# An mLSTM loop on one Trainium2 core: gate rows spread over the partitions by transfers through DRAM, and a second pair of PSUM banks

## The chip, the core and the metric

The kernel is one program on one core of a Trainium2 chip. TensorE (PE) multiplies and transposes into PSUM, which has eight banks of 128 x 512 fp32 numbers; VectorE (DVE), ScalarE (ACT) and GpSimd (POOL) work element by element; SyncE (SP) and ACT issue the transfers. Each engine has its own stream of instructions, and semaphores order them. The metric is the device time of one execution in microseconds, less is better. Before the change it is 3143.97 us, the median of three runs (3140.49 to 3146.07).

## What is computed

The reference is a chain of ten blocks on x (512 tokens of 1024 numbers). The first is a mixer whose left half is an mLSTM with four heads of 128, scanned in both directions; only that half is touched:

```python
L = 128; NC = S // L                      # 4 chunks of 128 tokens
b = jnp.cumsum(log_f per chunk, axis=-1)
D = jnp.where(upto, b[..., :, None] - b[..., None, :] + ai[..., None, :], -jnp.inf)
m_inter = b + m_in[..., None]
m = jnp.maximum(jnp.max(D, axis=-1), m_inter)
Smat = jnp.einsum('nhcld,nhcsd->nhcls', qc, kc) * jnp.exp(D - m[..., None])
s_inter = jnp.exp(m_inter - m)
num = (jnp.einsum('nhcls,nhcse->nhcle', Smat, vc)
       + s_inter[..., None] * jnp.einsum('nhcld,nhcde->nhcle', qc, C_in))
den = jnp.sum(Smat, axis=-1) + s_inter * jnp.einsum('nhcld,nhcd->nhcl', qc, n_in)
h = num / jnp.maximum(jnp.abs(den), jnp.exp(-m))[..., None]
```

C_in and n_in are the states ahead of each chunk, kv of the chunk before plus a decayed older state. The right half of the mixer is a neighbourhood attention, then come an output projection, a residual and a layer norm, and nine further blocks (cross attention, feed-forward, other mixers).

## The kernel before

All matrices of weights come as panels of 1 MB through three buffers (NB = 3): SP loads one (L2159), POOL splits it into a high and a low part (L2176, L2183; some high parts are ACT's, L588), PE multiplies with both (L467 to L469) and frees the buffer. The panels stand in one list for the whole program, so the loads and POOL run ahead into the next step until three buffers are full.

The first block is `stage_even` (L1007). Its input projection fills a_qk (queries and keys of four heads, transposed, channels on partitions), a_v (values with a column of ones), a_o and the operands of the attention. The gates of the four heads lie on partitions 0 to 3, as rows of 512 tokens: `rows[0:4, d, :]` is the running maximum of direction d and `rows[0:4, 2 + d, :]` the decay s_inter. ACT makes their exponentials in `row_exponentials` (L1079) behind the evacuation of the "o" job; PE then transposes gate rows into columns (L1304), which ACT copies to mcol (L1088), and the projection goes on.

At `phase_end` PE, ACT and DVE wait for each other. Then the loop runs: iteration j of eight is head h = j // 2 and direction d = j % 2.

- PE, `prepare(j)`: for d = 0 keys times queries of the head into bank 0 (L1319) and the transposed keys into bank 1 (L1322), after L1256 and L1102 of iteration j - 1 have read those banks. Then, once DVE has made the states of j - 1, two products with a one-hot matrix (one column of the identity repeated) copy row h of the gates to all 128 partitions: the maximum into bank 2 (L1328), the decay into bank 3 (L1329). Then kv, the product of scaled keys and values (L1333), into banks 4 and 5. PE's order is prepare(0), and for each j prepare(j + 1) and the numerators of j (L1347, L1349) into banks 6 and 7.
- ACT: scaled keys m_kp from bank 1 (L1102, four instructions), then the exponentials m_e (L1109, four).
- DVE: mtmp = mask - bank 2 (L1236), m_qs = queries x bank 3 (L1240), three steps of the state with kv and, as a scalar per partition, a column of bank 3 (L1246, L1249), m_e x bank 0 (L1256), then the outputs of j - 1 (L1212 to L1227), two more instructions for d = 1.

ACT also loads the bias tables rtab of the attention behind the loop, the first two ahead of the loop (L1092, L1093; L1028 is the transfer), the others during the attention. DVE adds a mask to a table (L1267) before its first use.

## Time and profile before

| | value |
|---|---|
| three runs, median (lowest, highest) | 3143.97 us (3140.49, 3146.07) |
| the profiled execution, its own time | 3149.86 us |
| its span, first to last instruction | 3147.8 us |
| PE busy (share of the span) | 2982.5 us (95%) |
| DVE, ACT, POOL busy | 896.7, 681.1, 1705.3 us |
| mean granted TensorE clock | 0.976 |

The page of the profile is read from the top: the busy time of each engine, the span in 40 slices, the transfers, the chain of work that ended last, and the costliest groups of instructions. "PE MATMUL PS<-a_row,par" is a matmul that writes PSUM and reads a_row and par.
### The profile page before, as it was taken

How to read it: one execution, taken by the hardware profiler on the slowest of the kernel's cores; microseconds unless marked ns; L12 is line 12 of the kernel's file. 1: busy time of each engine (PE TensorE's matmuls, PEld its weight loads, DVE VectorE, ACT ScalarE, POOL GpSimd, SP SyncE). 2: the span in 40 equal slices, each digit the busy share in tenths (PEclk: the TensorE clock that was granted, in tenths of full speed). 3: DMA queues.
4: the chain of work that ended last, by engine and by line, in shares of the span. 5: the costliest groups of instructions: out<-in, count | busy, mean ns of one | idle time of the engine just before them, and what ended most of it. 6: DMA issues, size and time to landing. Idle time of an engine off the chain costs nothing.

```text
span 3147.8 us, 35551 instructions
## 1 busy us (share of the span) xinstructions
PE 2982.5 (95%) x14824; PEld 2472.4 (79%) x14824; DVE 896.7 (28%) x1444; ACT 681.1 (22%) x1370; POOL 1705.3 (54%) x1449
## 2 busy tenths in 40 slices
PE   7898989999999989899999999799999998999998
PEld 6776878888887757788888888678888886788887
DVE  3535402301023185023110121733110147531102
ACT  1224412201011064122010130452010133321001
POOL 5540193566656511935666566635666565456663
PEclk9999999999999999999999999899999998899999
DMA  4221241323223201413322233002322232033322
GB/s 146 68 81 36 72 147 41 108 94 98 103 92 101 83 2 62 148 46 103 98 94 94 94 102 104 17 14 97 105 94 94 93 101 67 14 108 99 102 94 80
DMA packets 182496, 267.05 MB, mean 85 GB/s; under 512 B 6592, under 2 KB 145984, under 8 KB 182336
## 3 DMA queue, kind: packets, MB, share of 16 engines
q1 hardware_dynamic: 174240, 243.28, 23.5%
q10 hardware_dynamic: 8096, 21.49, 2.0%
q8 instruction: 117, 1.92, 0.3%
q14 instruction: 43, 0.35, 0.0%
HBM read 262.66 MB, written 2.10 MB: 84 GB/s over the span
## 4 chain that ended last, share of the span: by engine, by line
PE 79%; POOL 7%; DVE 7%; DMA 2%; ACT 2%; issue 1%; DVEq 0%; ACTq 0%; POOLq 0%
PE PS L467 23%; PE PS L468 23%; PE PS L469 23%; POOL wlo L2183 6%; PE PS L816 3%; PE PS L552 1%; PE PS L802 1%; PE PS L1356 1%; POOL whi L2176 1%; DVE nmx L1474 1%; PE PS L949 1%; DVE a_qk L1154 1%; ACT whi L588 1%; DVE d_a L1468 0%; PE PS L1869 0%
## 5 line engine op out<-in xcount | busy, mean ns | idle before, releaser
L2183 POOL TENSOR_TENSOR wlo<-raw,whi 128x512 fp32r<-128x512 f32 x920 | 1187.5, 1324 | 517.0 <-ACT whi L588 517.0
L467 PE MATMUL PS<-xT_hi,whi 128*128 128x512 f32 (+1 forms) x2304 | 852.2, 370 | 23.7 <-POOL wlo L2183 22.5
L469 PE MATMUL PS<-xT_hi,wlo 128*128 128x512 f32 (+1 forms) x2304 | 845.5, 367 | 0.0
L468 PE MATMUL PS<-xT_lo,whi 128*128 128x512 f32 (+1 forms) x2304 | 845.3, 367 | 0.0
L2176 POOL TENSOR_SCALAR whi<-raw 128x1024 fp32r<-128x1024 f32 x404 | 423.5, 1067 | 733.6 <-DMA raw<-ffn_w 227.5
L467 PEld LDWEIGHTS PS<-xT_hi,whi 128*128 128x128 f32 x2304 | 438.0, 190 | 100.4 <-POOL wlo L2183 13.6
L468 PEld LDWEIGHTS PS<-xT_lo,whi 128*128 128x128 f32 x2304 | 438.0, 190 | 71.6 <-issue 2.4
L469 PEld LDWEIGHTS PS<-xT_hi,wlo 128*128 128x128 f32 x2304 | 437.9, 190 | 70.1
L467 PE MATMUL PS<-whi,xT_hi 128*128 128x512 f32 x672 | 266.0, 396 | 25.8 <-ACT a_pre L1057 16.4
L992 DVE TENSOR_TENSOR htmp<-sil,PS 128x512 f32<-128x512 f32 x88 | 56.6, 684 | 803.4 <-ACT sil L977 803.4
L467 PE MATMUL PS<-whi,h_hi 128*128 128x512 f32 x704 | 274.9, 391 | 2.8 <-POOL wlo L2183 2.8
L469 PE MATMUL PS<-whi,h_lo 128*128 128x512 f32 x704 | 274.0, 389 | 0.0
L468 PE MATMUL PS<-wlo,h_hi 128*128 128x512 f32 x704 | 273.9, 389 | 0.0
L468 PE MATMUL PS<-wlo,xT_hi 128*128 128x512 f32 x672 | 263.2, 392 | 0.0
L469 PE MATMUL PS<-whi,xT_lo 128*128 128x512 f32 x672 | 263.0, 391 | 0.0
L977 ACT ACTIVATE sil<-PS 128x512 f32<-128x512 f32 x88 | 47.9, 596 | 813.0 <-PE PS L469 813.0
L690 DVE SCALAR_TENSOR_TENSOR x_row<-x_row,PS 128x1024 f32<-128x1024 f32 x40 | 48.8, 1221 | 564.3 <-PE PS L469 563.7
L467 PEld LDWEIGHTS PS<-whi,xT_hi 128*128 128x128 f32 x672 | 127.2, 189 | 57.2 <-ACT a_pre L1057 16.8
L467 PEld LDWEIGHTS PS<-whi,h_hi 128*128 128x128 f32 x704 | 132.1, 188 | 31.7 <-POOL wlo L2183 4.5
L469 PEld LDWEIGHTS PS<-whi,h_lo 128*128 128x128 f32 x704 | 132.2, 188 | 27.8
L468 PEld LDWEIGHTS PS<-wlo,h_hi 128*128 128x128 f32 x704 | 132.2, 188 | 26.9
L588 ACT ACTIVATE whi<-raw 128x1024 fp32r<-128x1024 f32 x56 | 56.1, 1052 | 448.9 <-DMA raw<-ffn_w_down 179.7
(361 smaller groups left out, 3164.5 us busy)
## 6 DMA issues: line engine op xcount, KB each, us to landing
raw<-ffn_w SPq DMA_DIRECT2D x66, 1024.0 KB, 5.0
raw<-ffn_w_gu SPq DMA_DIRECT2D x44, 1024.0 KB, 5.0
raw<-ffn_w_down SPq DMA_DIRECT2D x22, 1024.0 KB, 4.9
raw<-mem_wkv SPq DMA_DIRECT2D x16, 1024.0 KB, 5.2
raw<-even_w_in SPq DMA_DIRECT2D x14, 1024.0 KB, 5.3
raw<-ev_w_in SPq DMA_DIRECT2D x14, 1024.0 KB, 5.3
raw<-odd_w_in SPq DMA_DIRECT2D x12, 1024.0 KB, 5.1
raw<-od_w_in SPq DMA_DIRECT2D x10, 1024.0 KB, 5.1
```

Of the source, the lines that this page charges most:

```text
L467: pe.matmul(o, lhs[0], rhs[0], start=start, stop=False, skip_group_check=True)
L468: pe.matmul(o, lhs[0], rhs[1], start=False, stop=False, skip_group_check=True)
L469: return pe.matmul(o, lhs[1], rhs[0], start=False, stop=stop, skip_group_check=True)
L552: m = pe.transpose(PS[:, bank + b // 4, 128 * (b % 4):128 * (b % 4) + 128], src[:, 128 * b:128 * b + 128], ident)
L588: act.activation(whi[b][:, cs], raw[b][:, cs], ACT.Copy).then_inc(panel_hi_act, 1)
L690: step(dve.scalar_tensor_tensor(out=xt, in0=xt, scalar=ALPHA, in1=two_banks(t), op0=ALU.mult, op1=ALU.add, accum_out=zsum[:, t:t + 1]))
L802: m = pe.transpose(PS[:, A.ptb(u), 128 * k:128 * k + 128], A.p(u)[:, 128 * k:128 * k + 128], ident)
L816: m = pe.matmul(PS[:, A.ob(u), c0:c0 + dv], A.pt(u)[:, 128 * k:128 * k + 128], v, start=k == 0, stop=k == A.nk(u) - 1, skip_group_check=True)
L977: act.activation(sil[:, i % 2, :], PS[:, 2 * j.slot[0] + c, :], ACT.Silu).then_inc(sil_ready, 1)
L992: m = dve.tensor_tensor(htmp[:, i % 2, :], sil[:, i % 2, :], PS[:, 2 * j.slot[1] + c, :], ALU.mult)
L2176: pool.tensor_scalar(whi[b][:, cs], raw[b][:, cs], 1.0, 1.0, ALU.mult, ALU.mult).then_inc(panel_hi, 1)
L2183: m = pool.tensor_tensor(wlo[b][:, cs], raw[b][:, cs], whi[b][:, cs].bitcast(F32), ALU.subtract)
```

## The change

The gate rows take another way. Behind their exponentials ACT writes the four rows of each head to a DRAM tensor (`rows_dram`, 32 KB) and, once that has landed, reads two rows of an iteration (the maximum and the decay, each 512 numbers) back to all 128 partitions with one transfer of 512 KB (`broadcast_rows`). There are five homes for such a pair: m_rb01 (two, in the place of a_pre and wg, which rtab shares later) and m_rb234 (three, in the free part of area X). The pairs of iterations 0 and 1 are loaded during the projection, those of 2, 3 and 4 ahead of the loop, those of 5, 6 and 7 behind ACT's exponentials of iterations 2, 3 and 4. DVE reads the pair from SBUF in L1236, L1240 and L1249; the products L1328 and L1329 and their semaphore are gone. Banks 2 and 3 are then free, and keys times queries and the transposed keys use banks 0 and 1 for even heads and 2 and 3 for odd ones, so PE's wait ahead of L1319 is for iteration j - 3 in place of j - 1, and there is none for the second head. Since rtab lies where m_rb01 is, the first two bias tables are loaded at the end of ACT's loop. m_mrow moves to a place beside the gate rows.

```diff
--- before.py
+++ after.py
@@ -156,7 +156,6 @@
         wg_lo = w("wg_lo", [P, 828], F32R)
         mcol = w("mcol", [P, 3, 2, NT, 4])
         winmask = w("winmask", [P, 64])
-        m_mrow = w("m_mrow", [P, 2, 8])
         pre_at = w.off
         a_pre = w("a_pre", [P, 2, S + 4])
         wg = w("wg", [P, 8, 100])
@@ -165,10 +164,14 @@
         g_rows = w("g_rows", [P, 4, S])
         g_abs = w("g_abs", [P, 2, S])
         g_tmp = w("g_tmp", [P, S])
+        m_mrow = w("m_mrow", [P, 2, 8])
         g_min = a_row[0:4, 0:2, 512:1024]
         rows = a_row[:, :, 512:1024]
         w = Area("W", pre_at)
         rtab = w("rtab", [P, 2, 16, 64])
+
+        w = Area("W", pre_at)
+        m_rb01 = w("m_rb01", [P, 2, 2, S])
 
         w = Area("X")
         m_state = w("m_state", [P, NT, 129])
@@ -180,6 +183,7 @@
         m_qs = w("m_qs", [P, S])
         m_kp = w("m_kp", [P, S])
         m_out = w("m_out", [P, S])
+        m_rb234 = w("m_rb234", [P, 3, 2, S])
         w = Area("X")
         n_add = w("n_add", [P, 2, 512])
         n_p = w("n_p", [P, 3, 512])
@@ -1009,7 +1013,7 @@
                       lambda u: n_p[:, u % 3, :], lambda u: n_pt[:, u % 2, :], lambda u: u >= 8 * NT - NT)
             A.groups = NT
             names = ["gate_sum", "gate_rows", "gate_abs", "gate_ln", "wg_cut", "pre_ready", "conv_ready", "k_silu",
-                     "row_exp_in", "row_exps", "cols_psum", "cols_ready", "m_kq", "m_bcast", "m_kv",
+                     "row_exp_in", "row_exps", "cols_psum", "cols_ready", "rows_out", "m_kq", "m_kv",
                      "m_num", "m_arg", "m_qsi", "m_st", "m_sm", "m_kps", "m_exp", "m_out", "ones_ready"]
             G = {n: S_(n) for n in names}
             chunk = lambda c: slice(128 * c, 128 * c + 128)
@@ -1022,6 +1026,14 @@
             e_of = lambda j: m_e if j % 2 == 0 else m_e2
             qs_of = lambda j: m_qs if j % 2 == 0 else m_qs2
             state_of = lambda j: m_state if j % 2 == 0 else m_state2
+            kq_bank = lambda h: 2 * (h % 2)
+            row_home = [*(m_rb01[:, i] for i in range(2)), *(m_rb234[:, i] for i in range(3))]
+            rows_dram = nc.dram_tensor("mlstm_rows", (4, 4, S), F32).ap()
+            rb = lambda j: row_home[j % 5]
+
+            def broadcast_rows(act, j):
+                h, d = j // 2, j % 2
+                act.dma_start(rb(j), rows_dram[h, d:4:2, :].partition_broadcast(P)).then_inc(S_(f"rows_in{j % 5}"), 16)
 
             def load_table(act, h):
 
@@ -1084,13 +1096,18 @@
                     act.activation(rows[0:4, 2:4, :], rows[0:4, 2:4, :], ACT.Exp)
                     act.activation(g_rows[0:4, 2:4, :], g_rows[0:4, 2:4, :], ACT.Exp, scale=-1.0)
                     act.activation(g_abs[0:4, :, :], g_abs[0:4, :, :], ACT.Exp).then_inc(G["row_exps"], 1)
+                    act.wait_ge(G["row_exps"], 1)
+                    act.dma_start(rows_dram, rows[0:4, :, :]).then_inc(G["rows_out"], 16)
                     act.wait_ge(G["cols_psum"], 1)
                     act.activation(mcol[:, :, :, :, :].rearrange("p a b c d -> p (a b c d)"), PS[:, 7, 0:96], ACT.Copy)\
                         .then_inc(G["cols_ready"], 1)
+                    act.wait_ge(G["rows_out"], 16)
+                    for n in range(2):
+                        broadcast_rows(act, n)
                 evacuations(act, "act", jobs, evac, row_exponentials)
                 phase_end(act, "act")
-                load_table(act, 0)
-                load_table(act, 1)
+                for n in range(2, 5):
+                    broadcast_rows(act, n)
                 act.wait_ge(G["cols_ready"], 1)
                 for j in range(8):
                     h, d = j // 2, j % 2
@@ -1099,7 +1116,8 @@
 
                         act.wait_ge(G["m_kv"], j)
                     for c in range(NT):
-                        m = act.activation(m_kp[:, chunk(c)], PS[:, 1, chunk(c)], ACT.Copy, scale=mcol[:, 2, d, c, h:h + 1])
+                        m = act.activation(m_kp[:, chunk(c)], PS[:, kq_bank(h) + 1, chunk(c)], ACT.Copy,
+                                           scale=mcol[:, 2, d, c, h:h + 1])
                     m.then_inc(G["m_kps"], 1)
                     act.wait_ge(G["m_arg"], j + 1)
                     if j >= 2:
@@ -1108,6 +1126,15 @@
                     for c in range(NT):
                         m = act.activation(e_of(j)[:, chunk(c)], mtmp[:, chunk(c)], ACT.Exp, bias=mcol[:, 0, d, c, h:h + 1])
                     m.then_inc(G["m_exp"], 1)
+                    if 2 <= j < 5:
+
+                        act.wait_ge(G["m_st"], j - 1)
+                        broadcast_rows(act, j + 3)
+                    if j == 7:
+
+                        act.wait_ge(G["m_st"], 7)
+                        load_table(act, 0)
+                        load_table(act, 1)
                 phase_end(act, "act")
 
                 def exps(u):
@@ -1228,16 +1255,16 @@
 
                 for j in range(8):
                     h, d = j // 2, j % 2
-                    dve.wait_ge(G["m_bcast"], j + 1)
+                    dve.wait_ge(S_(f"rows_in{j % 5}"), 16 * (j // 5 + 1))
                     if j >= 1:
 
                         dve.wait_ge(G["m_exp"], j)
                     mask = pcol("ge" if d == 0 else "le")
                     dve.tensor_tensor(mtmp[:, :].rearrange("p (c l) -> p c l", c=NT),
                                       mask.unsqueeze(1).to_broadcast([P, NT, 128]),
-                                      PS[:, 2, :].rearrange("p (c l) -> p c l", c=NT), ALU.subtract).then_inc(G["m_arg"], 1)
-
-                    dve.tensor_tensor(qs_of(j)[:, :], a_qk[:, h, :], PS[:, 3, :], ALU.mult).then_inc(G["m_qsi"], 1)
+                                      rb(j)[:, 0, :].rearrange("p (c l) -> p c l", c=NT), ALU.subtract).then_inc(G["m_arg"], 1)
+
+                    dve.tensor_tensor(qs_of(j)[:, :], a_qk[:, h, :], rb(j)[:, 1, :], ALU.mult).then_inc(G["m_qsi"], 1)
                     dve.wait_ge(G["m_kv"], j + 1)
                     order = [0, 1, 2, 3] if d == 0 else [3, 2, 1, 0]
                     kv = lambda c: PS[:, 4 + c // 2, 129 * (c % 2):129 * (c % 2) + 129]
@@ -1247,13 +1274,13 @@
                     for n in (1, 2):
                         c, nx = order[n], order[n + 1]
                         m = dve.scalar_tensor_tensor(out=state[:, nx, :], in0=state[:, c, :],
-                                                     scalar=PS[:, 3, last[c]:last[c] + 1], in1=kv(c),
+                                                     scalar=rb(j)[:, 1, last[c]:last[c] + 1], in1=kv(c),
                                                      op0=ALU.mult, op1=ALU.add)
                         if n == 1:
                             step(m)
                     m.then_inc(G["m_st"], 1)
                     dve.wait_ge(G["m_exp"], j + 1)
-                    dve.tensor_tensor(e_of(j)[:, :], e_of(j)[:, :], PS[:, 0, :], ALU.mult).then_inc(G["m_sm"], 1)
+                    dve.tensor_tensor(e_of(j)[:, :], e_of(j)[:, :], PS[:, kq_bank(h), :], ALU.mult).then_inc(G["m_sm"], 1)
                     if j >= 1:
                         outputs(j - 1)
                 outputs(7)
@@ -1311,23 +1338,19 @@
 
                     h, d = j // 2, j % 2
                     if d == 0:
-                        if j >= 1:
-
-                            pe.wait_ge(G["m_sm"], j)
-                            pe.wait_ge(G["m_kps"], j)
+                        if j >= 4:
+
+                            pe.wait_ge(G["m_sm"], j - 2)
+                            pe.wait_ge(G["m_kps"], j - 2)
                         for c in range(NT):
-                            pe.matmul(PS[:, 0, chunk(c)], a_qk[:, 4 + h, chunk(c)], a_qk[:, h, chunk(c)],
+                            pe.matmul(PS[:, kq_bank(h), chunk(c)], a_qk[:, 4 + h, chunk(c)], a_qk[:, h, chunk(c)],
                                       start=True, stop=True, skip_group_check=True)
                         for c in range(NT):
-                            m = pe.transpose(PS[:, 1, chunk(c)], a_qk[:, 4 + h, chunk(c)], ident)
+                            m = pe.transpose(PS[:, kq_bank(h) + 1, chunk(c)], a_qk[:, 4 + h, chunk(c)], ident)
                         m.then_inc(G["m_kq"], 1)
                     if j >= 1:
 
                         pe.wait_ge(G["m_st"], j)
-                    one_hot = ident[:, h:h + 1].to_broadcast([P, P])
-                    pe.matmul(PS[:, 2, :], one_hot, rows[:, d, :], start=True, stop=True, skip_group_check=True)
-                    pe.matmul(PS[:, 3, :], one_hot, rows[:, 2 + d, :], start=True, stop=True, skip_group_check=True)\
-                        .then_inc(G["m_bcast"], 1)
                     pe.wait_ge(G["m_kps"], j + 1)
                     for c in orders[d][0:3]:
                         m = pe.matmul(PS[:, 4 + c // 2, 129 * (c % 2):129 * (c % 2) + 129], m_kp[:, chunk(c)],
```

## Rows read from the trace of the kernel before

**Rows 1.** Busy time of each engine in stretches of the loop, PEclk the granted clock.
```profile
core 0: us, PE busy (x) PEld busy (x) DVE busy (x) ACT busy (x) POOL busy (x), PEclk, DMA share, GB/s
...
227.99:240.02 12.03, 9.76 (x61) 7.46 (x61) 9.51 (x25) 4.71 (x16) 0.00 (x0) 1.00 0.00 1
240.02:245.06 5.04, 5.04 (x18) 3.30 (x19) 1.21 (x6) 1.14 (x4) 0.00 (x0) 0.66 0.00 0
255.20:258.60 3.40, 3.35 (x14) 3.08 (x14) 0.00 (x0) 0.00 (x0) 0.00 (x0) 0.50 0.00 0
```

**Rows 2.** The chain that ended last, in time, of one head: start, us, what.
```profile
227.99 1.16 PE PS L1319 x8
...
231.34 0.69 DVE mtmp L1236
```

**Rows 3.** The waits from 203 to 262 us: in total, times, longest.
```profile
DVE mtmp L1236 <- PE PS L1329: 35.1, 5, 25.9
```

**Rows 4.** DVE's timeline in the loop: start, us, instruction, idle before it.
```profile
209.91 0.29 DVE L1246 COPY m_state<-PS 128x129 f32<-128x129 f32 x1
...
213.05 0.69 DVE L1236 TENSOR_TENSOR mtmp<-par,PS 128x512 f32<-128x512 f32 x1 [1.48 <-PE PS L1329]
...
219.32 0.69 DVE L1236 TENSOR_TENSOR mtmp<-par,PS 128x512 f32<-128x512 f32 x1 [2.00 <-PE PS L1329]
...
223.62 0.69 DVE L1226 TENSOR_TENSOR a_row<-a_row,m_out 128x512 f32<-128x512 f32 x1
...
245.06 0.69 DVE L1236 TENSOR_TENSOR mtmp<-par,PS 128x512 f32<-128x512 f32 x1 [3.69 <-PE PS L1329]
...
261.79 1.23 DVE L1267 TENSOR_TENSOR rtab<-rtab,winmask 128x1024 f32<-128x1024 f32 x1 [0.24 <-DVE a_row L1227]
```

**Rows 5.** POOL's timeline, the split of a panel at 70 and at 210 us.
```profile
70.24 6.75 POOL L2183 TENSOR_TENSOR wlo<-raw,whi 128x512 fp32r<-128x512 f32 x4
...
210.11 4.95 POOL L2183 TENSOR_TENSOR wlo<-raw,whi 128x512 fp32r<-128x512 f32 x4
```

**Rows 6.** PE's timeline in the loop.
```profile
227.99 1.16 PE L1319 MATMUL PS<-a_qk 128*128 128x128 f32 x8 [2.14 <-DVE m_e L1256]
...
229.43 1.02 PE L1328 MATMUL PS<-a_row,par 128*128 128x512 f32 x2
...
231.15 0.83 PE L1333 MATMUL PS<-a_v,m_kp 128*128 128x129 f32 x6
231.81 0.61 PE L1347 MATMUL PS<-a_v,m_e 128*128 128x129 f32 x4
...
233.15 0.39 PE L1349 MATMUL PS<-m_state,m_qs 128*128 128x129 f32 x2
...
240.02 1.25 PE L1319 MATMUL PS<-a_qk 128*128 128x128 f32 x8 [2.14 <-DVE m_e L1256]
...
255.22 1.20 PE L1347 MATMUL PS<-a_v,m_e 128*128 128x129 f32 x4 [3.63 <-DVE a_row L1220]
```

**Rows 7.** ACT's timeline in the loop.
```profile
206.95 1.14 ACT L1102 ACTIVATE m_kp<-PS,mcol 128x128 f32<-128x128 f32 x4 [1.78 <-PE PS L1322]
...
251.53 1.28 ACT L1109 ACTIVATE m_e<-mtmp,mcol 128x128 f32<-128x128 f32 x4 [3.46 <-DVE mtmp L1236]
```

**Rows 8.** Groups of DVE instructions, 70 to 75.8 us, then 90.5 to 102 us.
```profile
L1154 DVE SCALAR_TENSOR_TENSOR a_qk<-a_pre,par,a_qk 128x512 f32<-128x512 f32 x4 | 6.4, 1589 | 0.1
...
L1154 DVE SCALAR_TENSOR_TENSOR a_qk<-a_pre,par,a_qk 128x512 f32<-128x512 f32 x14 | 10.5, 752 | 0.5
```

**Rows 9.** The loads of ln_gb: duration of the issue in ns, then landing.
```profile
L747 ACTq DMA_DIRECT2D ln_gb<-ln_b x10: 450/452/1172, 31.7 to 2786.0; - x10
...
DMA to landing us min/median/max: 3.4/5.1/7.8
```

**Rows 10.** ACT's timeline behind the copy to mcol.
```profile
191.88 2.42 ACT L1075 ACTIVATE b_qT<-PS,par 128x512 f32<-128x512 f32 x4 [10.85 <-PE PS L469]
```

**Rows 11.** The loads of rtab.
```profile
DMA to landing us min/median/max: 3.4/3.7/6.0
```

**Rows 12.** Transfers from 0 to 345 us: count, size, median us to landing.
```profile
wg<-gates_w ACTq DMA_DIRECT2D x1, 400.0 KB, 13.7
```

## The prediction

> **What bounds the kernel now.** The page comes first: PE is busy nearly all of the span and carries most of the chain that ended last. That is an average over stages. The change lies in one, the mLSTM loop of the first stage, so the next view is that of the stretches there, between 205.3 us (first product of keys times queries) and 261.8 us (first instruction of the neighbourhood attention). One head, two of the eight iterations, takes 12.03 us; PE is busy 9.76 us of it, DVE 9.51 us [rows 1]. Neither is idle for long, so what counts is who waits for whom. The chain in order of time answers that for one head: it runs on DVE up to L1256, then for 3.35 us on PE, from L1319 at 227.99 (keys times queries) over the transposes and the one-hot products to DVE's L1236 at 231.34 [rows 2]. The waits of the stretch say the same: DVE waited for the products of L1329 five times, 35.1 us, of which 25.9 are the first wait, with the end of the projections in it [rows 3]. In DVE's timeline the others are 1.48, 2.00 (twice) and 3.69 us, ahead of iterations 1, 2, 4 and 6; ahead of 3, 5 and 7 there is none [rows 4]. So DVE with its many small steps almost fills the loop, and the products hold it up four times. What PE is busy with beyond that is largely the products themselves.
>
> Nothing behind the loop takes the time up again: the three panels of the output projection that fit into the buffers are split by 215.06 us [rows 5], and PE uses them only after the attention. A microsecond won in the loop should be one won at the end.
>
> **The change, part by part.** (1) The products go: 1.72 us of PE in each of eight iterations (L1328 and L1329 from 229.43 to L1333 at 231.15) [rows 6]. What that is worth is not 8 times 1.72 but DVE's idle time ahead of L1236, 1.48 + 2.00 + 2.00 + 3.69 = 9.2 us [rows 4]. With the rows in SBUF, L1236 of iteration j waits only for the rows and for the exponentials of j-1, which DVE has waited for already.
>
> (2) The first iteration. L1236 and L1240 no longer stand behind L1319 and the products; they run while PE and ACT work. What is late next is ACT's scaled keys, done at 206.95 + 1.14 = 208.1, and L1333 behind them, 0.83 us, so 209.0 [rows 6, 7]. L1246 started at 209.91 [rows 4]: 0.9 us more, 10.1 in all.
>
> (3) What is late next in the others? DVE needs keys times values (kv) at L1246, 1.2 us after L1236. For an even iteration PE makes keys times queries of the next head right behind the numerators of the even iteration before it, in the other pair of banks, 1.44 us (227.99 to 229.43) [rows 6], well ahead. Counted from L1236 of the odd iteration, ACT's exponentials are done after 0.7 + 1.28 us, its keys 1.14 us later, kv 0.83 us later: 4.0 us [rows 6, 7]. DVE comes to the next L1246 after about 5.5 us (iteration and outputs 4.3, L1236 and L1240 1.2). With 1.5 us to spare nothing is lost in the steady heads; at the first turn, where the numerators of iteration 0 stand in front, up to 0.6. I take 0 and keep 0.6 for the range.
>
> (4) L1236 and L1240 take their second operand from SBUF in place of PSUM. Alone that costs nothing: L1236 took 0.69 us, L1226 with all operands in SBUF 0.69 us [rows 4]. Beside POOL it is another matter. L1154, which reads two tensors in SBUF, took 752 ns at 90 to 102 us and 1589 ns at 70 to 76 us [rows 8], where POOL was splitting a panel as it does in the loop from 210.11 to 215.06 [rows 5]. L1236 and L1240 of iteration 1 will lie there. The loss is 0 to 0.9 us each, 0 to 1.8 us; I take the middle, 0.9, because part of it passes while DVE would wait for the exponentials anyway.
>
> Here a rule speaks against the change. The Trainium skill, SBUF — State Buffer, section SBUF: two separate sides, says that a VectorE instruction with two inputs in SBUF contends with a GpSimd instruction that reads SBUF, and one blocks while the other runs. The rows of L1154 agree. By the rule alone the loss would be the full 1.8 us, and the sum 0.9 us smaller.
>
> (5) PE's clock. With the products gone PE has less to do between its waits. In the stretch before, the granted clock was 1.00 (2.4 GHz) in the head from 227.99, 0.66 over 240.0 to 245.1, and 0.50 (1.2 GHz) at the last numerators [rows 1]. Ahead of the falls PE stood idle, 2.14 us before L1319 at 240.02 and 3.63 us before L1347 at 255.22 [rows 6]. The first made DVE's wait 3.69 in place of 2.00 us [rows 4], 1.7 us. After the change PE pauses between the transposes of head 0 (206.8) and kv at 208.1, and again until kv of iteration 1, for which ACT has exponentials and keys to do (208.1 + 1.28 + 1.14 = 210.5). A fall there is likelier than before. At the lower level the numerators took 3.4 us, at the upper one 1.73 (231.81 to 233.54) [rows 1, 6]. Bounds: nothing, and 4 us (two more falls with their numerators). I take one more fall at 1.7 us, the nearest row.
>
> (6) The transfers. The rows go out once (32 KB) and come back as eight broadcasts of 512 KB. ACT issues each in about 0.45 us, by the load of ln_gb, a broadcast of the same size [rows 9]. The write and the first two stand ahead of an evacuation for which ACT waited 10.85 us [rows 10]: hidden. Three come behind the projections in place of two tables, at most 0.5 us more, against 1.78 us that ACT idled before its first keys [rows 7]: hidden. Three are issued behind the exponentials of iterations 2 to 4, while those run: nothing, at most 0.45 us each. Landing took 3.4 to 7.8 us [rows 9]; the closest need is that of iteration 2, 10 us after the issue. Were the cover gone, DVE would wait for the difference.
>
> (7) The two bias tables are loaded behind the exponentials of iteration 7 (L1109, done at 252.81) in place of 205.3 us. DVE wants the first at L1267 (261.79) [rows 4, 7]. The 9.0 us between are numerators and outputs and stay; 0.4 us of issue and 3.7 us of landing (at most 6.0) [rows 11] fit in: nothing, with 2.6 us of cover or more.
>
> **The sum**: 10.1 - 0.9 - 1.7 = 7.5 us. The profiled execution took 3149.9 us (span 3147.8 and 2.1 around it), so 3142.4. The three runs lie from 3140.5 to 3146.1, median 3144.0, 5.9 us below it with the same work in the loop; the forecast for such a median is 3144.0 - 7.5 = 3136.5 us.
>
> **The rivals.** A, the low clock takes the place of the products. PE's work in an iteration without them is 0.72 (half of L1319 and the transposes) + 0.66 (L1333, 231.15 to 231.81) + 1.6 (numerators) = 3.0 us, at the lower level 1.9 times that (3.4 to 1.73) or 5.7 us, against DVE's (12.03 - 2.00) / 2 = 5.0 [rows 1, 4, 6]. Were the clock down for the whole loop, PE would set an iteration at 5.7 us in place of 6.0: 8 x 0.3 + 0.9 = 3.3 us won, 3140.7. For it: the pauses above. Against it: PE kept its clock in the head from 227.99 [rows 1] over the same kind of wait as before 240.02, and its longest pause in a steady head would be near 1.5 us. The Trainium skill, TensorE: Matmul & The Clock Gate, Part 1, says that the throttled state is the default and activity releases it, which is this rival's rule; the falls at 240 and 255 us agree.
>
> B, kv becomes the late one, by 1 us at each of four heads: 7.5 - 4 = 3.5 us won, 3140.5. The 1.5 us to spare in (3) speak against it. That the change does not do what it says, because keys times queries still stand behind the numerators in PE's order and the second pair of banks frees nothing, is this same case.
>
> C, slower: the broadcasts come too late. Three are issued together, so with T us each the one for iteration 4 is there after 3T, and DVE wants it about 21 us after the issue. From T = 7 us on DVE waits, and from T = 9.5 us on the wait exceeds the 7.5 us won. The load of wg took 13.7 us [rows 12]; at that, 41 - 21 = 20 us are lost against 7.5 won: 3156.5. Against it: that load stood among others at the start of the kernel, and ln_gb's broadcasts never passed 7.8 us [rows 9].
>
> **How the numbers follow.** A measurement here can tell 0.2%, 6.3 us, from no change. The forecast, DVE sets the loop and 6.3 to 10.1 us are won: 0.67. A or B, 2 to 6 us won: 0.28. C: 0.05. Hence faster 0.67, same 0.28, slower 0.05. The range: 10.1 us won and 2 us for the scatter of a median of three, 3132; contention 1.8, clock 4 and kv 0.6 at their ends leave 3.7 us won, 3140.3, and 1.7 us of scatter, 3142.
>
> **What would show it.** Right: L1236's idle time falls from 35.1 us to little more than the first wait; a head in the middle takes about 10.0 us; L1240 of iteration 1 takes over 1 us, the later ones 0.69. Wrong: DVE idle at L1246 behind L1333, at a granted clock of 0.5 (A) or 1.0 (B); L1236 idle behind a transfer (C); L1267 idle behind rtab (7). The forecast would fail too if the attention behind the loop started slower than it does now.

## The result, and the profile after

The changed kernel takes 3133.29 us, the median of seven runs (3130.52 to 3139.26), beside 3143.97 (3140.45 to 3150.23, seven runs) for the kernel before on the same chip: a ratio of 0.9968 (95% interval 0.9957 to 0.9979), or 10.7 us less. The forecast was 3136.5 (3132 to 3142). A second timing of the same two kernels gave 3135.18 (five runs) beside 3147.13 (nine runs), 0.9959 [0.9945, 0.9973].

The profiled execution is the fastest of its seven, that of before was above its median, so their difference of 19.3 us is no measure of the change. Three lines of the page after:

```profile
span 3128.7 us, 35502 instructions
PE 2967.5 (95%) x14792; PEld 2464.1 (79%) x14792; DVE 896.4 (29%) x1444; ACT 681.0 (22%) x1370; POOL 1711.8 (55%) x1449
...
PE 79%; DVE 7%; POOL 7%; ACT 2%; DMA 2%; issue 1%; DVEq 0%; ACTq 0%; POOLq 0%
```

PE lost 32 instructions, DVE none. The view of the waits from 197 to 255 us (in total, times, longest) shows what became of [rows 3]:

```profile
DVE mtmp L1263 <- ACTq L445: 22.5, 1, 22.5
ACT m_e L1127 <- DVE mtmp L1263: 16.6, 7, 4.0
...
PE PS L1356 <- ACT m_kp L1119: 8.2, 7, 1.4
...
DVE scol L1239 <- PE PS L1372: 3.7, 2, 3.2
```

L1263 is the former L1236. It waits once, for the end of the projection (ACTq L445 is the meeting of the engines there); the four waits for the products are gone. PE now waits seven times for ACT's scaled keys.

I take the loop from PE's first keys times queries (L1319 before, L1346 after) to DVE's first addition for the attention (L1267, now L1294). It took 56.53 us before (205.26 to 261.79) and 48.48 us after (206.45 to 254.93), 8.05 less. DVE's timeline (start, us, instruction, idle time before it), which answers to [rows 4]:

```profile
206.48 0.69 DVE L1263 TENSOR_TENSOR mtmp<-par,m_rb 128x512 f32<-128x512 f32 x1 [22.48 <-ACTq L445]
...
210.31 0.29 DVE L1273 COPY m_state<-PS 128x129 f32<-128x129 f32 x1 [2.53 <-PE PS L1356]
...
211.88 0.93 DVE L1263 TENSOR_TENSOR mtmp<-par,m_rb 128x512 f32<-128x512 f32 x1
212.74 1.75 DVE L1267 TENSOR_TENSOR m_qs<-a_qk,m_rb 128x512 f32<-128x512 f32 x1
...
216.16 0.71 DVE L1240 SCALAR_TENSOR_TENSOR scol<-scol 128x4 f32<-128x4 f32 x1
...
221.04 0.16 DVE L1240 SCALAR_TENSOR_TENSOR scol<-scol 128x4 f32<-128x4 f32 x1
...
231.35 0.16 DVE L1239 COPY scol<-PS 128x4 f32<-128x4 f32 x1 [0.49 <-PE PS L1372]
...
251.74 0.16 DVE L1239 COPY scol<-PS 128x4 f32<-128x4 f32 x1 [3.22 <-PE PS L1372]
...
254.93 1.22 DVE L1294 TENSOR_TENSOR rtab<-rtab,winmask 128x1024 f32<-128x1024 f32 x1 [0.24 <-DVE a_row L1254]
```

Between the first wait (2.53 us, for kv) and the last (3.22 us, for the last numerators) DVE is idle once, 0.49 us. In iteration 1 three instructions are long: L1263 0.93, L1267 1.75, and a step on four numbers per partition, L1240, 0.71 in place of 0.16. (These are line numbers of the changed kernel: its L1267 is the L1240 of before and of the prediction, its L1240 the L1213 of before.) POOL's timeline shows the split of a panel over exactly these:

```profile
208.98 2.06 POOL L2199 TENSOR_SCALAR whi<-raw 128x1024 fp32r<-128x1024 f32 x2 [3.88 <-DMA raw<-even_w_out]
211.00 5.86 POOL L2206 TENSOR_TENSOR wlo<-raw,whi 128x512 fp32r<-128x512 f32 x4
```

The stretches of the two middle heads and of the last numerators, with the granted clock in the sixth place behind the length (columns as in [rows 1]):

```profile
217.93:228.01 10.08, 7.41 (x58) 6.72 (x58) 9.49 (x26) 4.85 (x17) 0.00 (x0) 1.00 0.29 104
228.01:238.52 10.51, 8.24 (x52) 7.59 (x52) 9.50 (x26) 4.59 (x16) 0.00 (x0) 0.84 0.14 51
...
248.67:251.70 3.03, 3.03 (x14) 2.74 (x14) 0.00 (x0) 0.00 (x0) 0.00 (x0) 0.56 0.09 37
```

A head takes 10.08 us at a clock of 1.00 and 10.51 with one fall in it, in place of 12.03.

ACT's timeline around the start of the loop, and the transfers from 150 to 258 us (count, size, median us to landing):

```profile
203.93 2.42 ACT L1087 ACTIVATE b_qT<-PS,par 128x512 f32<-128x512 f32 x4 [8.45 <-PE PS L473]
206.53 1.41 ACTq L1036 DMA_DIRECT2D m_rb<-mlstm_rows  x3
208.14 1.14 ACT L1119 ACTIVATE m_kp<-PS,mcol 128x128 f32<-128x128 f32 x4 [1.78 <-PE PS L1349]
```

```profile
m_rb<-mlstm_rows ACTq DMA_DIRECT2D x8, 512.0 KB, 5.0
...
rtab<-rpb ACTq DMA_DIRECT2D x2, 512.0 KB, 3.9
mlstm_rows<-a_row ACTq DMA_DIRECT2D x1, 32.0 KB
```

The three issues end at 207.94, 0.2 us before the keys could start. Ahead of the loop the new transfers cost nothing: before and after, ACT waits 22.3 us ahead of its copy to mcol, with the write inside, and 24.5 us lie from that copy to PE's first product. No instruction of DVE waited for a row.

### The profile page after: what moved, and what is told of

It reads as the page before. It is cut to its first block, busy times and chain, and to the rows that moved or that the text cites. A ratio compares the mean times of both kernels' runs of the same rounds, so it can differ in the third digit from the quotient of the medians.

```text
span 3128.7 us, 35502 instructions
## 1 busy us (share of the span) xinstructions
PE 2967.5 (95%) x14792; PEld 2464.1 (79%) x14792; DVE 896.4 (29%) x1444; ACT 681.0 (22%) x1370; POOL 1711.8 (55%) x1449
## 4 chain that ended last, share of the span: by engine, by line
PE 79%; DVE 7%; POOL 7%; ACT 2%; DMA 2%; issue 1%; DVEq 0%; ACTq 0%; POOLq 0%
PE PS L471 23%; PE PS L473 23%; PE PS L472 23%; POOL wlo L2206 6%; PE PS L820 3%; PE PS L806 1%; PE PS L556 1%; PE PS L1379 1%; POOL whi L2199 1%; DVE nmx L1497 1%; PE PS L953 1%; DVE a_qk L1181 1%; ACT whi L592 1%; DVE d_a L1491 1%; PE PS L1892 0%
```

## The experiments

The edits are against the changed kernel. "Loop" is the stretch above; "clock low" gives the places, in us from its start, where the record shows TensorE's clock at the lower of its two levels; a stretch can end behind the loop. Where not said otherwise, a kernel was run once, and its total stands beside one run of the kernel before. The loops are single profiles too, and each has its own falls of the clock, so what two of them differ by is not the edit alone.

**What each part is worth.** Three kernels go back from after towards before, a step at a time.

e1_one_pair puts keys times queries back into one pair of banks:

```diff
-            kq_bank = lambda h: 2 * (h % 2)
+            kq_bank = lambda h: 0
...
-                        if j >= 4:
...
-                            pe.wait_ge(G["m_sm"], j - 2)
-                            pe.wait_ge(G["m_kps"], j - 2)
+                        if j >= 1:
...
+                            pe.wait_ge(G["m_sm"], j)
+                            pe.wait_ge(G["m_kps"], j)
```

> The rows come through DRAM as in the changed kernel, but keys times queries and the transposed keys keep the one pair of banks 0 and 1, with the wait of before. The loop is counted from the first product of keys times queries to the first addition of the bias table: 56.5 us in the profile before, 48.5 in the profile after. If the waits for the products are the whole gain, the loop takes 48.5 to 49.5 us. If the second pair of banks carries part of it, keys times queries of the next head start only behind m_e x bank (m_sm) of the odd iteration; 1.0 + 0.44 + 1.14 + 0.83 = 3.4 us later kv is there, against 2.7 us after which DVE asks for it, so 0.7 us or more at each of three heads: 51 us at the full clock, and up to 56 if PE's longer pauses bring its clock down.

Measured: 3139.62 us (before: 3152.13), loop 53.42, clock low at 1.5 to 11.7 and 45.8 to 59.5. The waits from 203 to 262 us:

```profile
DVE mtmp L1263 <- ACTq L445: 22.5, 1, 22.5
...
ACT m_kp L1119 <- PE PS L1349: 10.8, 4, 3.9
...
DVE m_state L1273 <- PE PS L1356: 7.5, 4, 3.3
...
PE PS L1346 <- DVE m_e L1283: 5.4, 3, 2.5
```

Without the second pair PE makes keys times queries only behind DVE's L1283 of the head before; ACT's keys and kv follow, and DVE waits at L1273 (3.26, 1.61, 1.31 and 1.31 us) in place of L1263. The second pair is worth 53.42 - 48.48 = 4.9 us in these profiles. Of that 4.2 us are the three waits behind iteration 0, the two of 1.31 us at a clock of 1.00; in after DVE never waits there. Most of the rest is the first wait (3.26 in place of 2.53 us), with the clock low from 1.5 us on.

e2_products_unread also makes the one-hot products, in banks that nobody reads; nothing of the result is left out:

```diff
+                    one_hot = ident[:, h:h + 1].to_broadcast([P, P])
+                    pe.matmul(PS[:, 2, :], one_hot, rows[:, d, :], start=True, stop=True, skip_group_check=True)
+                    pe.matmul(PS[:, 3, :], one_hot, rows[:, 2 + d, :], start=True, stop=True, skip_group_check=True)\
+                        .then_inc(G["m_bcast"], 1)
```

> As the one-pair kernel, with the one-hot products put back on PE into banks 2 and 3, which nobody reads and nobody waits for. Two theories of what the products cost: as a wait of DVE's (then this kernel stays near the one-pair kernel, at most 1.7 us per head later through kv behind them, 51 to 54 us, and its clock is higher), or as PE's work (then it goes back to 56 us or more). It also shows the granted clock with PE as busy as before: if activity keeps the clock up, the share over the loop is above that of the one-pair kernel.

Measured: 3143.73 us (3152.13), loop 55.68. Clock low at 22.0 to 25.4, 35.7 to 39.1 and 49.3 to 52.7. This is 55.68 - 53.42 = 2.3 us more than e1, not 8 x 1.72. DVE's waits at L1273:

```profile
209.11 0.29 DVE L1273 COPY m_state<-PS 128x129 f32<-128x129 f32 x1 [2.69 <-PE PS L1360]
...
219.00 0.29 DVE L1273 COPY m_state<-PS 128x129 f32<-128x129 f32 x1 [0.93 <-PE PS L1360]
...
232.16 0.29 DVE L1273 COPY m_state<-PS 128x129 f32<-128x129 f32 x1 [3.15 <-PE PS L1360]
...
245.34 0.29 DVE L1273 COPY m_state<-PS 128x129 f32<-128x129 f32 x1 [3.16 <-PE PS L1360]
```

The first two are shorter than in e1, the second also because DVE lost 0.55 us in L1240 ahead of it. The whole growth stands in the two heads whose products PE made at the lower clock, so 2.3 us is the price of the work with these falls; at a clock of 1.00 it is not shown to cost anything. PE was busier, and the granted clock over the loop was 0.91, against 0.83 in e1.

e3_products_waited makes DVE wait for them too, as before; L1264 still reads its rows from SBUF:

```diff
+                    dve.wait_ge(G["m_bcast"], j + 1)
```

> As the kernel with the unread products, and DVE waits for them ahead of its first subtraction, as before the change, though it reads the rows from SBUF. Against the unread products this adds the wait alone. Theory: the four idle stretches of DVE come back, some 2 us at each even iteration and 1.5 at the first odd one, and the loop takes 56 to 58 us, like before. Rival (the gain came from the place that DVE reads): it stays within 1 us of the kernel with the unread products.

Measured: 3150.37 us (3152.13), loop 60.84. Its waits are those of before, with one more behind a fall of the clock (1.53, 2.06, 3.75 and 3.75 us in place of 1.48, 2.00, 2.00 and 3.69):

```profile
DVE mtmp L1264 <- PE PS L1357: 35.4, 4, 25.9
...
ACT m_kp L1119 <- PE PS L1350: 11.4, 4, 3.6
...
DVE mtmp L1264 <- issue: 1.5, 1, 1.5
```

The wait by itself is 60.84 - 55.68 = 5.2 us. Against the kernel before, e3 has the same order of waits and the rows in SBUF, and is 4.3 us slower: its first two iterations lie beside POOL's split (0.84, 1.52, 1.02 and 1.76 us in place of 4 x 0.69, 2.4 us), and the other 1.9 us are that fall. So the way from before to after reads 56.53 + 4.3 (rows from SBUF, and a fall) - 5.2 (wait) - 2.3 (PE's work) - 4.9 (second pair) = 48.5.

**The contention.** e4_panel_held loads the third panel of the output projection only behind the loop, so that POOL splits nothing during iteration 1:

```diff
+                if n == 16:
+                    sp.wait_ge(phase["dve"], 2)
```

> The changed kernel, but the third panel of the output projection is loaded only after the loop, so POOL splits nothing beside it. In the changed kernel's profile L1263 and L1267 of iteration 1 took 0.93 and 1.75 us and a small step of the outputs 0.71 in place of 0.68, 0.68 and 0.16: 1.9 us more. Theory: POOL's reads cause them and DVE sets the loop, so all three come back to 0.7, 0.7 and 0.2 us and the loop takes 46.6 us (48.5 less 1.9). Rival: the stretch waits for PE at its low clock anyway and the loop keeps 48.5 us, give or take 0.5.

Measured: 3133.78 us (3152.13), loop 50.24, clock low at 5.1 to 11.9 and 42.6 to 56.3. DVE's timeline:

```profile
210.26 0.29 DVE L1273 COPY m_state<-PS 128x129 f32<-128x129 f32 x1 [3.24 <-PE PS L1356]
...
211.83 0.68 DVE L1263 TENSOR_TENSOR mtmp<-par,m_rb 128x512 f32<-128x512 f32 x1
212.44 0.68 DVE L1267 TENSOR_TENSOR m_qs<-a_qk,m_rb 128x512 f32<-128x512 f32 x1
213.27 0.29 DVE L1273 COPY m_state<-PS 128x129 f32<-128x129 f32 x1 [0.15 <-PE PS L1356]
...
216.28 0.16 DVE L1239 COPY scol<-PS 128x4 f32<-128x4 f32 x1 [1.35 <-PE PS L1372]
216.48 0.16 DVE L1240 SCALAR_TENSOR_TENSOR scol<-scol 128x4 f32<-128x4 f32 x1
```

All three durations are back at 0.68, 0.68 and 0.16, so POOL's split was their cause. The loop isn't shorter: DVE waits 0.15, 1.35 and, at L1273 of iteration 2, 1.55 us for PE, whose clock is low there, and it comes out 1.8 us longer. The first wait, 3.24 us in place of 2.53, has another cause, on ACT:

```profile
205.76 2.23 ACTq L1036 DMA_DIRECT2D m_rb<-mlstm_rows  x3
```

The three issues took 2.23 us in place of 1.41 (the third 1.31 in place of 0.49) and held up the keys, which start at 208.09. That the contention costs the loop its 1.9 us isn't borne out; e8 against e7, below, asks it again.

**The turn at the start.** e5_turn_first transposes the keys of a head before it multiplies keys and queries (with a semaphore of its own for the latter), since ACT waits for the transposes:

```diff
-                            pe.matmul(PS[:, kq_bank(h), chunk(c)], a_qk[:, 4 + h, chunk(c)], a_qk[:, h, chunk(c)],
-                                      start=True, stop=True, skip_group_check=True)
-                        for c in range(NT):
...
+                        for c in range(NT):
+                            m = pe.matmul(PS[:, kq_bank(h), chunk(c)], a_qk[:, 4 + h, chunk(c)], a_qk[:, h, chunk(c)],
+                                      start=True, stop=True, skip_group_check=True)
+                        m.then_inc(G["m_qk"], 1)
```

> The changed kernel with the transposes of the keys ahead of keys times queries on PE, and a semaphore of its own for keys times queries. In the changed kernel DVE idles 2.5 us in iteration 0 for the product of keys and values, behind 1.0 us of keys times queries, the transposes and ACT's keys. Theory: that wait shrinks by the 1.0 us, and the loop by as much where the clock allows it: 47.5 us (48.5 less 1.0). Rival: PE's clock falls in the pause that opens behind its first products and takes the microsecond back, so the loop stays between 48 and 50 us.

Measured: 3134.77 us (3140.04); the loop from DVE's first instruction 47.99 against 48.45 of after. Of these 0.46 us only 0.11 is the first wait, 2.42 in place of 2.53 us; the rest isn't the turn's: the wait of 0.49 us in the middle of after didn't come, with no fall there, and the tail took 7.41 us in place of 7.10. DVE's line and ACT's timeline say why the wait hardly shrank:

```profile
210.65 0.29 DVE L1273 COPY m_state<-PS 128x129 f32<-128x129 f32 x1 [2.42 <-PE PS L1358]
...
206.97 1.41 ACTq L1036 DMA_DIRECT2D m_rb<-mlstm_rows  x3
208.48 1.14 ACT L1119 ACTIVATE m_kp<-PS,mcol 128x128 f32<-128x128 f32 x4 [1.68 <-PE PS L1347]
```

The keys start 0.1 us behind the end of the three issues (208.38). With the transposes earlier, the issues became the late ones: the cover of 0.2 us was used up.

**The tail.** e6_tail_banks gives the numerators of iteration 7 banks 0 and 1, free by then, so that they needn't wait for DVE to read those of iteration 6:

```diff
+            num_bank = lambda j: 0 if j == 7 else 6
...
-                    if j >= 1:
+                    if 1 <= j < 7:
```

> The changed kernel with the numerators of iteration 7 in banks 0 and 1, which are free by then, so PE does not wait for the outputs of iteration 6 ahead of them. In the changed kernel PE idled 3.95 us there and DVE 3.2 us behind them. Theory: they start 1.5 us earlier (the outputs of iteration 6) and the end of the loop moves by that, 47.0 us; if PE's clock does not fall in the shorter pause, up to 1.5 us more, 45.5. Rival: the end is held by something else (the bias tables, loaded 0.8 us ahead) and the loop keeps 48.5 us, or ends with DVE idle behind rtab.

Measured: 3131.02 us (3140.04), loop 46.72, 1.8 us less than after. PE's timeline, and DVE's behind it:

```profile
246.56 1.23 PE L1371 MATMUL PS<-a_v,m_e 128*128 128x129 f32 x4 [2.46 <-DVE m_e L1284]
...
249.83 0.16 DVE L1240 COPY scol<-PS 128x4 f32<-128x4 f32 x1 [1.92 <-PE PS L1373]
```

From the outputs of iteration 6 to the end the loop takes 5.80 us in place of 7.10 (7.41 in e11, below), so the tail's banks are worth 1.3 to 1.6 us. The rest is again the wait of 0.49 us in the middle, which didn't come.

e7_turn_and_tail joins the two, e8_all_three holds the panel too (the edits are those above).

> Both edits, transposes first and the last numerators in banks 0 and 1. They act at the two ends of the loop, so their gains should add: 46.0 us (48.5 less 1.0 and 1.5), between 44.5 and 48 us with PE's clock as it falls. Rival: the clock gives part back, above 47.5 us.

> Both edits and the third panel held back to the end of the loop. Holding it took POOL's contention away (the durations of iteration 1 came back to 0.68 us) but that loop took 50.2 us, with the clock low from 5.1 to 11.9 us of it. Two theories. The 1.9 us of contention only filled a time in which PE at its low clock would have been late: then this kernel takes the same as the one without the hold, within 1 us, if their clocks are alike. Or contention costs its 1.9 us and the look before had bad luck with the clock: then it takes 44 to 45 us.

Measured: e7 3132.58 us (3140.04), from DVE's first instruction 46.29; e8 3125.55 us (3140.04), 46.03. The gain of e7 is in its tail, 4.76 us in place of 7.10. At the start nothing was won: the clock was low from 1.3 us of the loop, kv (L1359) took 1.66 us in place of 0.94, and DVE waited 3.15 us. So this pair of profiles doesn't show that the two gains add.

Holding the panel changes the loop by 0.3 us in e8 against e7, and that lies in the tail (4.40 against 4.76 us). From the first state (L1274) to L1264 of iteration 2 e7 takes 7.48 us and e8 7.44, though L1264 and L1268 of iteration 1 took 1.33 and 1.75 us in e7 and 0.68 each in e8. In both the clock was low there (1.3 to 11.5, 5.0 to 11.9). The idle times of e8 in iterations 0 and 1 are those of e4 (3.24, 0.15, 1.35): the first is again ACT's issues, 2.22 us, the others are DVE, quicker, waiting for PE.

e9_issue_behind is e8 with the broadcasts of iterations 2 to 4 issued behind the keys of iteration 0, five runs:

```diff
-                for n in range(2, 5):
-                    broadcast_rows(act, n)
...
+                    for n in range(2, 5) if j == 0 else ():
+                        broadcast_rows(act, n)
```

> The kernel with all three edits, and the three broadcasts ahead of the loop issued behind ACT's keys of iteration 0. With the transposes first the wait of iteration 0 shrank only from 2.5 to 2.4 us: ACT was still issuing those broadcasts (1.4 us from the end of the projections) when the transposes were done. Theory: the issue had become the late one; now DVE's first wait falls by another 0.7 to 1.0 us and the loop, counted from DVE's first instruction, from 46.0 to about 45.2 us; three milliseconds and 3121 to 3127 us in all, 16 to 22 us below before. Rival: the wait stays, because PE's low clock sets the product of keys and values.

Measured: 3130.46 us (3125.71 to 3133.40), 0.9942 [0.9930, 0.9955] of before; the profiled execution is its slowest, the loop from DVE's first instruction 47.13. ACT's timeline and DVE's:

```profile
206.43 0.37 ACTq L1037 DMA_DIRECT2D m_rb<-mlstm_rows  x1
...
206.82 1.32 ACTq L1037 DMA_DIRECT2D m_rb<-mlstm_rows  x1
...
208.71 1.28 ACT L1128 ACTIVATE m_e<-mtmp,mcol 128x128 f32<-128x128 f32 x4 [1.25 <-issue]
...
208.49 0.29 DVE L1274 COPY m_state<-PS 128x129 f32<-128x129 f32 x1 [1.61 <-PE PS L1359]
...
210.02 0.69 DVE L1285 TENSOR_TENSOR m_e<-m_e,PS 128x512 f32<-128x512 f32 x1 [0.48 <-ACT m_e L1128]
```

The first wait fell to 1.61 us as hoped. Then one issue took 1.32 us, which held the exponentials and DVE for 0.48, and the clock fell once more, at 31.8 to 35.2 us. The microsecond was given back. The long issue doesn't belong to the move: each of the three kernels that hold the panel has one of 1.3 us there (e4, e8, e9), and none of the nine others with the broadcasts has, where they took 0.37 to 0.49 us. Why is open. The moved issues without the held panel weren't run.

**The clock.** e10_kept_busy gives PE two matmuls in each of the eight iterations (the expectation has them from the second on; in the kernel they stand in the first too) into unused columns, which nobody reads. Again nothing is left out; four runs:

```diff
+                    for n in range(2):
+                        pe.matmul(PS[:, 4, 258:512], ident, a_qk[:, h, 0:254], start=True, stop=True, skip_group_check=True)
```

> The changed kernel with two matmuls of 254 columns per iteration on PE, from the second on, ahead of the wait for ACT's keys, into unused columns of bank 4, unread. In that place PE idles 1.1 to 1.4 us at most iterations. Theory: PE's activity sets its clock; kept busy it stays at the upper level from iteration 1 to 6, and the loop takes 47 to 48.5 us with the low stretches only at its start and end. Rival: the 0.86 us of extra work come on top where PE is late, and the loop takes 49 to 51 us with the clock as before.

Measured: 3136.81 us (3134.19 to 3139.03), 0.9964 [0.9951, 0.9978] of before, loop 47.57. Its stretches:

```profile
204.90:247.50 42.60, 33.15 (x233) 29.28 (x234) 37.20 (x89) 18.54 (x64) 7.87 (x6) 1.00 0.33 117
247.50:252.50 5.00, 1.82 (x10) 1.55 (x8) 2.77 (x8) 0.00 (x0) 0.00 (x0) 0.50 0.00 0
```

The clock stays at its upper level up to the tail, and the loop is 0.8 to 0.9 us shorter than in the two profiles of after, of which the tail is 0.4 to 0.7 (6.67 us). The total isn't shorter: its median lies 1.6 us above that of after on the same chip (e11, below), with overlapping intervals.

**The two kernels again.** e11_after_again is the changed kernel, five runs, e12_before_again the kernel before.

> The changed kernel once more, for a second profile of it and for a timing beside the others. What differs between two executions of it is where PE's clock falls. Theory: the loop takes 48 to 51 us, the rest behind the loop varies by some us of its own, and the ratio to before is 0.996 to 0.998. Rival: the 10.7 us first measured are more than the loop (8.1 us in the profiles) because something else in the program got faster; then the blocks behind the first are again shorter than those of the kernel before.

> The kernel before the change once more, for a second profile of it. Theory: its loop takes 56 to 60 us, by where PE's clock falls, and the blocks behind the first add up to something else than the 2750 us of its first profile, by up to 10 us. Rival: both repeat within 1 us, so that the 11 us by which the rest of the two profiles differ would belong to the change.

Measured: e11 3135.18 us (3133.34 to 3139.03), loop 48.32, clock low at 5.9 to 9.3 and 40.0 to 53.7 (in the first profile after at 5.0 to 8.4, 22.1 to 25.5, 42.6 to 46.0 and, behind the loop's end, 49.4 to 52.8). e12 3143.46 us, loop 56.53, the same as in the first profile to 0.01 us, and the same waits:

```profile
DVE mtmp L1236 <- PE PS L1329: 35.1, 5, 25.9
```

So the loop repeats to 0.2 us in two profiles of each kernel, and its 8.1 us are the change's. What lies behind it doesn't repeat so well. From the last layer-norm instruction of the first block to that of the last, all of it unchanged code, in the order of its length, with the time at the lower clock in it (sums over the clock's record):

```
               blocks 2-10   low clock   7th     9th block
e8                2737.2        88      339.8    246.9
e4                2738.2        89      339.8    246.0
after             2738.5        91      340.1    249.4
e6                2739.1        95      340.3    249.2
e7                2740.6       104      340.4    248.6
e1                2741.3        95      340.1    248.8
e5                2741.5        94      340.5    248.9
e9                2742.1       102      342.7    249.4
after (e11)       2743.4       108      340.5    249.1
before (e12)      2744.0        99      342.3    251.6
e3                2744.6       100      342.5    252.0
e2                2745.1        99      340.3    251.9
e10               2748.2       119      342.4    252.1
before            2750.0       112      342.9    252.1
```

The spread of 12.8 us is larger than what the change moves in the loop, and mostly goes with the time at the lower clock. It has its part in e8's low total and in e10's high one.

## Why the prediction came out as it did, step by step

The total lies inside the range, and that the kernel got faster was the likeliest outcome. But the sum of 7.5 us came near the loop's 8.1 partly by luck: terms that were too large and too small made up for each other. The two timings have 10.7 and 12 us.

(1) **The waits for the products**, 9.2 us: they went, all four. What the sum missed is to what this is owed. On the way over e3, e2 and e1 taking the wait away is worth 5.2 us, the work of the products 2.3, and the second pair of banks 4.9, together 12.4, against the 4.3 by which e3 is slower than the kernel before (2.4 from the rows in SBUF beside POOL's split, 1.9 from one more fall of the clock). Each share has in it what the falls of its profiles cost; at a clock of 1.00 what is shown is that the four waits went and that one pair of banks brings 1.31 us for a head in their place. The step credited the lot to the rows, and the pair only entered in step (3), as the reason for no new wait. With one pair the loop would have won 3.1 us (56.53 - 53.42), and DVE would have waited 7.5 us at L1273. That is rival B (3.5 us won, kv late): it was the second pair that kept it away.

(2) **The first iteration**, 0.9 us: from PE's first product to the first state it took 4.65 us before and 3.86 after, 0.8.

(3) **kv is not late**: right. DVE never waits at L1273 behind iteration 0, and PE waited for ACT, not DVE for PE.

(4) **The contention**, 0.9 us: the place and the cause were right, the size was not. L1263 and L1267 of iteration 1 took 0.93 and 1.75 us, 1.3 more than 0.69 each, and a third instruction that the step didn't name, L1240 on four numbers, 0.55 more: 1.9 in all, just outside the bound of 1.8. By the Trainium skill (SBUF — State Buffer, section SBUF: two separate sides) one of the two engines is blocked while the other's instruction runs; the three rows agree, and the full 1.8 us that it gave was nearer to what the instructions lost than the 0.9 taken. The instructions of iteration 1 with one operand in PSUM kept their time under the same split (the pair of L1276 0.73 us, L1283 0.68). But in e4, and in e8 against e7, the loop gets nothing back in iterations 1 and 2 when the loss goes: DVE then waits for PE, which is late at its low clock. With that clock as it is, the term was closer to nothing; what it would be at the upper level no run shows.

(5) **The clock**, 1.7 us for one more fall: the number of falls was right in the first profile. The loop has three stretches at the lower level, 10.2 us together, against two before (from 35.7 to 39.1 and from 49.3 us on), 10.6 us. The price was not: they cost DVE 0.49 us of idle time between the first wait and the tail, and in e11, with two stretches and 11.7 us, none. The step took a fall at the price that it had under the old order, where keys times queries stood right behind DVE; with one pair of banks e2 has it still, 3.15 us of waiting with a fall against 0.93 without. With the second pair PE has slack for most of it. Rival A's case, the low clock for the whole loop, didn't come: PE kept 1.00 over 217.93 to 228.01. (Its 5.7 us per iteration came from a ratio of 1.9; 3.4 to 1.73 is 2.0, and that gives 5.9 us and 1.7 us won, not 3.3.) The Trainium skill (TensorE: Matmul & The Clock Gate, Part 1) has activity release the throttle; e10, where the clock was 1.00 for 42.6 us with more work, agrees, and so does e2 against e1 (0.91 and 0.83).

(6) **The transfers**, nothing: right, landing in 5.0 us against a need of 10. The write took ACT 1.23 us to issue, 22 us ahead of the copy to mcol. The cover at the start of the loop was 0.2 us, not the 1.78 named against 0.5. The two tables of before had already filled 0.82 us of that wait, and the three issues, 1.41 us, fill nearly all of it. e5 used it up. Rival C had nothing for it.

(7) **The bias tables**, nothing: right, L1294 is idle 0.24 us behind DVE's own L1254, as L1267 was.

Put together for the loop: 9.17 + 0.8 - 1.9 - 0.5 = 7.6, and 0.5 more in places that no step had: 0.3 in the tail (7.10 in place of 7.41 us from the outputs of iteration 6; e11 has 7.41, so this is where the clock fell) and two tenths spread over DVE's other instructions. That is 8.1 us. The two timed differences, 10.7 and 12.0 us, are larger by 2.6 and 3.9. The interval of the first, 6.6 to 13.5 us, holds the 8.1, that of the second, 8.5 to 17.3 us, just misses it, so a gain outside the loop isn't clearly shown. That a microsecond won in the loop is one won at the end can't be tested closer than that: the blocks behind differ by more, with where the clock falls in them. Whether the shift of everything by 8 us decides that, or chance does, stays open: the profiles of before (two) and of kernels with the rows through DRAM (twelve) overlap.

The best version timed is e9, with a median 4.7 us below that of after on the same chip, its interval [0.9930, 0.9955] overlapping that of after [0.9945, 0.9973]. Of its parts the tail's banks are shown by themselves (e6, 1.3 to 1.6 us of the loop). The turned order alone brought 0.1 us (e5), and the held panel nothing, with a long issue beside it each time. e8, without the moved issues, has the lower single run and the shorter loop, and was run once.

## What to carry to other kernels

Where one engine's waits are to go, ask which wait was hidden right behind: here the rows in SBUF won 3.1 us without the second pair of banks and 8.1 with it, and the slack that it gave PE made a fall of the clock cheap too. Cost a slowed instruction by what its engine would wait for anyway, not by its own length. Before a difference of a microsecond goes to an edit, look up where in the loop it lies: in e5 and e6 part of it was a fall of the clock that didn't come. And read a change of some microseconds from the stretch that it touches, since unchanged blocks differ by more from one profile to the next.

## What the runs showed of the hardware

- An instruction of DVE that reads two tensors in SBUF is slowed beside POOL's split of a panel even when it is tiny: L1240, four numbers per partition, took 0.71 us in place of 0.16, and 0.16 again with the panel held (e4). L1283 and the pair of L1276, with an operand in PSUM, kept 0.68 and 0.73 us under the same split, which itself took 5.86 us in place of the 5.01 of the panel before.
- With matmuls that nobody reads the granted clock was 1.00 over 42.6 us of the loop (e10, one profile), where e11 had 0.96 over 39.7 us. Two one-hot products per iteration went with 0.91 over the loop in place of 0.83 (e2, e1).
- The clock fell to its lower level with no long pause ahead of it: in after at 22.1 us of the loop, where PE's longest idle time since the keys times queries at 215.51 was 1.38 us.
- The clock fell at the same places of the loop in both profiles of the kernel before, and at different ones in those of after.
- An issue of a broadcast on ACT took 0.37 to 0.49 us, but one near the start of the loop 1.3 us in each of the three kernels that hold the panel back. The write of 32 KB to DRAM took 1.23 us to issue.
